# Rotary rotation of the even step by transfers within SBUF, with products and sums moved to GpSimd, and a constant folded into the exponentials

**Trace summary.** How to read it: one execution, slowest core, us unless ns; L and a number is a source line. 1 busy time by engine, 2 the same in 40 slices (tenths; PEclk the granted TensorE clock), 3 DMA queues, 4 the chain that set the end, 5 groups by cost and what they waited for, 6 DMA issues and landing times. The chain is left out here.

```text
span 2580.2 us, 53001 instructions
## 1 busy us (share of the span) xinstructions
PE 2533.3 (98%) x19890; PEld 2241.4 (87%) x19890; DVE 1866.7 (72%) x3007; ACT 1273.0 (49%) x1755; POOL 383.0 (15%) x376
## 2 busy tenths in 40 slices
PE   8999999999999999999999999999999999999998
PEld 8988888788888888888888888888888888888887
DVE  6777777676665666666889999998666666666676
ACT  6444444455543444344565656565555334433445
POOL 0111111111110111001111222221111001100112
PEclk9999999999999999999999999999999999999999
DMA  7333333255555555555554454545555555555553
GB/s 264 103 117 117 108 127 109 92 180 179 182 192 187 188 188 186 194 181 195 163 195 165 161 173 157 173 146 196 174 184 195 185 190 181 193 191 183 186 172 131
DMA packets 66019, 437.65 MB, mean 170 GB/s; under 512 B 9456, under 2 KB 10864, under 8 KB 17904
## 3 DMA queue, kind: packets, MB, share of 16 engines
q1 hardware_dynamic: 62064, 435.31, 49.6%
q10 hardware_dynamic: 3840, 0.70, 0.1%
HBM read 433.88 MB, written 2.10 MB: 169 GB/s over the span
## 5 line engine op out<-in xcount | busy, mean ns | idle before, releaser
L314 DVE TENSOR_TENSOR w_low<-w_raw,w_high 128x1024 fp32r<-128x1024 f32 x840 | 1061.6, 1266 | 370.2 <-ACT w_high L309 361.8
L309 ACT ACTIVATE w_high<-w_raw 128x1024 fp32r<-128x1024 f32 x839 | 885.6, 1059 | 867.0 <-PE acc L359 854.5
L324 PE MATMUL acc<-h_split,w_high 128*128 128x512 f32 x3840 | 978.6, 394 | 6.2 <-DVE arena L381 5.1
L324 PEld LDWEIGHTS acc<-h_split,w_high 128*128 128x128 f32 x3840 | 689.2, 189 | 129.5 <-issue 5.4
L359 PEld LDWEIGHTS acc<-h_split,w_low 128*128 128x128 f32 x4576 | 628.5, 191 | 39.9
L359 PE MATMUL acc<-h_split,w_low 128*128 128x256 f32 x4576 | 656.7, 282 | 0.0
L324 PE MATMUL acc<-mix_split,w_high 128*128 128x512 f32 x1904 | 484.9, 394 | 1.6 <-DVE x_residual L926 1.5
L324 PEld LDWEIGHTS acc<-mix_split,w_high 128*128 128x128 f32 x1904 | 340.1, 189 | 62.7 <-DVE x_residual L926 1.7
L487 POOL TENSOR_TENSOR arena<-arena,norm_scale 128x256 f32<-128x256 f32 x152 | 177.3, 1166 | 1418.1 <-DVE arena L381 1418.1
L359 PEld LDWEIGHTS acc<-mix_split,w_low 128*128 128x128 f32 x1904 | 263.1, 190 | 21.7 <-DVE w_low L314 0.6
L359 PE MATMUL acc<-mix_split,w_low 128*128 128x256 f32 x1904 | 269.8, 282 | 0.1
(11 more groups left out here) (277 smaller groups left out, 1540.6 us busy)
## 6 DMA issues: line engine op xcount, KB each, us to landing
w_raw<-w_gu SPq DMA_DIRECT2D x176, 1024.0 KB, 4.8
w_raw<-w_down SPq DMA_DIRECT2D x64, 1024.0 KB, 4.9
w_raw<-w_odd SPq DMA_DIRECT2D x64, 1024.0 KB, 4.9
w_raw<-w_even SPq DMA_DIRECT2D x49, 1024.0 KB, 5.0
w_raw<-w_down SPq DMA_DIRECT2D x32, 768.0 KB, 4.2
w_raw<-w_odd_out SPq DMA_DIRECT2D x12, 1024.0 KB, 5.0
w_raw<-w_even_out SPq DMA_DIRECT2D x10, 1024.0 KB, 4.8
w_raw<-w_even_out SPq DMA_DIRECT2D x6, 896.0 KB, 4.6
```

The costliest lines, as they stand in the source:

```text
L309: act.activation(wh[:, self.res, ks], raw[:, self.raw, ks], ACT.Copy).then_inc(high_done, 1)
L314: dve.tensor_tensor(wl[:, self.res, ks], raw[:, self.raw, ks], wh[:, self.res, ks].bitcast(F32), ALU.subtract).then_inc(low_done, 1)
L324: pe.matmul(acc[self.acc][:, 0:2 * T], wh[:, self.res, k], flat(both), start=k == 0, stop=stop)
```

**Starting point.**

| what | value |
|---|---|
| time, median of 3 runs | 2582.98 us (2582.31 to 2583.99) |
| profiled execution: time / span | 2582.0 us / 2580.2 us |
| TensorE products busy | 2533.3 us, 98% |
| TensorE weight loads busy | 2241.4 us, 87% |
| VectorE busy | 1866.7 us, 72% |
| ScalarE busy | 1273.0 us, 49% |
| GpSimd busy | 383.0 us, 15% |
| weights and rest read | 433.88 MB, 169 GB/s |
| mean granted TensorE clock | 0.997 |

**Reference program.**

```python
def partial_rope(x, cos, sin):
    half = ROPE_DIM // 2                                   # 8
    x1, x2, xp = x[..., :half], x[..., half:ROPE_DIM], x[..., ROPE_DIM:]
    return jnp.concatenate([x1 * cos - x2 * sin, x2 * cos + x1 * sin, xp], axis=-1)

def rwkv7_time_mix(p, mu, w0, w_up, a0, a_up, g_up, k_k, k_a, r_k, ln_w, ln_b):
    ...
    w_log = -jax.nn.softplus(-(w0 + jnp.tanh(wl) @ w_up)) - 0.5
    decay = jnp.exp(-jnp.exp(w_log))                       # = exp(-exp(-0.5) * sigmoid(...))
    a = jax.nn.sigmoid(a0 + al @ a_up)
    kk = heads(k * k_k)
    kk = kk / jnp.maximum(jnp.linalg.norm(kk, axis=-1, keepdims=True), 1e-12)
    k = k * (1.0 + (a - 1.0) * k_a)
    ...                                                    # recurrence over the tokens
    bonus = (jnp.sum(r_h * k_h * r_k, axis=-1, keepdims=True) * v_h)
    return ((yn + bonus) * g)
```

**Modification.** The product with `rot` is gone. Four transfers per step, issued by ScalarE behind its two sigmoids, copy the 8-row pieces of `aqk` to the swapped rows of `aro`, whose other rows are set to zero once; the sign goes into the table of sines. GpSimd multiplies by the sines, adds to the product with the cosines, and also forms the bonus term `rkb` in two products instead of VectorE's one instruction. The factor -exp(-0.5) is no longer multiplied onto `lw`, but given to the exponentials as their scale and to the two bias columns. The product of `xm[:, 1]` with the key weight is folded into a later instruction. VectorE forms `xm` in the order k, v, r instead of k, r, v.

```diff
@@ constants
-            c[r:r + 8, C_SIN:C_SIN + T] = np.sin(ang)
+            c[r:r + 8, C_SIN:C_SIN + T] = np.sin(ang) if half else -np.sin(ang)
@@ GpSimd, even_step
                 for c in range(2):
                     pool.tensor_tensor(qk[:, c], aqk[:, c], cst[:, C_COS:C_COS + T], ALU.mult).then_inc(S["at_cos"], 1)
+                pool.wait_ge(S["rw_xr"], j + 1)
+                pool.wait_ge(S["rw_par"], 32 * j + 32)
+                pool.tensor_tensor(rkb, xm[:, 0], pj[:, P_RK:P_RK + 1].broadcast_to([P, T]), ALU.mult).then_inc(S["rw_rk"], 1)
+                pool.wait_ge(S["at_rot"], 64 * j + 64)
+                for c in range(2):
+                    pool.tensor_tensor(aro[:, c], aro[:, c], cst[:, C_SIN:C_SIN + T], ALU.mult).then_inc(S["at_sin"], 1)
+                for c in range(2):
+                    pool.wait_ge(S["at_cos"], 2 * j + c + 1)
+                    pool.wait_ge(S["at_sin"], 2 * j + c + 1)
+                    pool.tensor_tensor(qk[:, c], qk[:, c], aro[:, c], ALU.add).then_inc(S["at_qk"], 1)
+                pool.wait_ge(S["rw_prep"], 7 * j + 3)
+                pool.wait_ge(S["rw_rk"], 2 * j + 1)
+                pool.tensor_tensor(rkb, rkb, d3[:, 0], ALU.mult).then_inc(S["rw_rk"], 1)
                 pool.wait_ge(S["rw_L"], 4 * j + 4)
@@ ScalarE, even_step
                 act.activation(ag, bank(0)[:, 0:T], ACT.Sigmoid, bias=pj[:, P_A0:P_A0 + 1]).then_inc(S["rw_a"], 1)
+                act.wait_ge(evac_done, 6 * j + 9)
+                act.wait_ge(S["at_zero"], 1)
+                if j > 0:
+                    act.wait_ge(S["at_qk"], 2 * j)
+                for r in (0, 64):
+                    for to, at in ((r, r + 8), (r + 8, r)):
+                        act.dma_start(aro[to:to + 8], aqk[at:at + 8]).then_inc(S["at_rot"], 16)
                 act.wait_ge(S["rw_xv"], j + 1)
                 act.activation(d3[:, 2], xm[:, 1], ACT.Square, scale=pj[:, P_KK:P_KK + 1]).then_inc(S["rw_sq"], 1)
...
-                    act.activation(e1[:, c], b_sum[:, c], ACT.Exp, bias=nbm[:, c:c + 1]).then_inc(S["rw_e1"], 1)
-                    act.activation(e2[:, c], b_sum[:, c, 1:], ACT.Exp, bias=pbm[:, c:c + 1], scale=-1.0).then_inc(S["rw_e2"], 1)
+                    act.activation(e1[:, c], b_sum[:, c], ACT.Exp, bias=nbm[:, c:c + 1], scale=NEG_EXP_HALF).then_inc(S["rw_e1"], 1)
+                    act.activation(e2[:, c], b_sum[:, c, 1:], ACT.Exp, bias=pbm[:, c:c + 1], scale=-NEG_EXP_HALF).then_inc(S["rw_e2"], 1)
@@ VectorE, once
+            dve.memset(aro, 0.0).then_inc(S["at_zero"], 1)
@@ VectorE, even_step
-                for c, name in ((1, "rw_xk"), (0, "rw_xr"), (2, "rw_xv")):
+                for c, name in ((1, "rw_xk"), (2, "rw_xv"), (0, "rw_xr")):
...
                 dve.wait_ge(S["rw_sig"], j + 1)
-                dve.tensor_scalar(lw, lw, NEG_EXP_HALF, None, ALU.mult).then_inc(S["rw_prep"], 1)
-                waits(dve, j + 1, "rw_xk", "rw_xr", "rw_xv")
-                dve.tensor_scalar(d3[:, 1], xm[:, 1], pj[:, P_KK:P_KK + 1], None, ALU.mult).then_inc(S["rw_kk"], 1)
...
-                dve.tensor_scalar(nbm, mid, -1.0, None, ALU.mult).then_inc(S["rw_mid"], 1)
-                dve.tensor_scalar(pbm, mid, 1.0, None, ALU.mult).then_inc(S["rw_mid"], 1)
+                dve.tensor_scalar(nbm, mid, -NEG_EXP_HALF, None, ALU.mult).then_inc(S["rw_mid"], 1)
+                dve.tensor_scalar(pbm, mid, NEG_EXP_HALF, None, ALU.mult).then_inc(S["rw_mid"], 1)
...
-                dve.tensor_tensor(d3[:, 1], d3[:, 1], otmp, ALU.mult).then_inc(S["rw_prep"], 1)
+                dve.scalar_tensor_tensor(d3[:, 1], xm[:, 1], pj[:, P_KK:P_KK + 1], otmp, ALU.mult, ALU.mult).then_inc(S["rw_kk"], 1)
...
-                dve.scalar_tensor_tensor(rkb, xm[:, 0], pj[:, P_RK:P_RK + 1], d3[:, 0], ALU.mult, ALU.mult).then_inc(S["rw_rk"], 1)
...
-                dve.wait_ge(S["at_rot"], j + 1)
-                dve.tensor_tensor(aro, bank(3).rearrange("p (a b) -> p a b", a=2), bc(cst[:, C_SIN:C_SIN + T], 2), ALU.mult).then_inc(S["at_sin"], 1)
-                dve.wait_ge(S["at_sin"], j + 1)
-                dve.wait_ge(S["at_cos"], 2 * j + 2)
-                dve.tensor_tensor(qk, qk, aro, ALU.add).then_inc(S["at_qk"], 1)
@@ TensorE, even_step
-                pe.wait_ge(evac_done, 6 * j + 9)
-                pe.matmul(bank(3), rot, flat(aqk), start=True, stop=True).then_inc(S["at_rot"], 1)
                 dense(16)
...
-                waits(pe, j + 1, "at_sin", "rw_ssmax")
+                waits(pe, j + 1, "rw_ssmax")
...
-                waits(pe, j + 1, "at_qk")
+                pe.wait_ge(S["at_qk"], 2 * j + 2)
...
+                pe.wait_ge(S["rw_rk"], 2 * j + 2)
                 pe.matmul(bank(0)[:, 0:T], head_ones, rkb, start=True, stop=True).then_inc(S["rw_bonus"], 1)
```

More of the change, by code:

```diff
@@ L29 @@
 LOG_SHIFT = 24
-C_ONES, C_HEAD, C_ROT = 0, 128, 256
-C_ID = 384
+C_ONES, C_HEAD = 0, 128
+C_ID = 256
 C_TRI = C_ID + P
@@ L60, in shape_constants @@
     c[:, C_HEAD:C_HEAD + P] = (i[:, None] // 64 == i[None, :] // 64)
[L61 to L64, removed]
     s, t = i[:, None], i[None, :]
@@ L221, in build @@
         head_ones = cst[:, C_HEAD:C_HEAD + P]
-        rot = cst[:, C_ROT:C_ROT + P]
         def half_mask(l):
@@ L274, in build @@
             "rw_sum rw_g rw_out rw_end",
-            "at_rot at_sin at_cos at_qk at_s at_sm at_mx at_nb at_p at_rc at_w0 at_w at_wT at_wt at_vT at_vn at_o at_ss at_ln",
+            "at_zero at_rot at_sin at_cos at_qk at_s at_sm at_mx at_nb at_p at_rc at_w0 at_w at_wT at_wt at_vT at_vn at_o at_ss at_ln",
             "at_rs at_on at_oT at_out at_end",
@@ L637, in even_step @@
                 if more:
-                    waits(act, j + 1, "rw_rk", "rw_t1", "rw_kk", "rw_sq", "rw_a")
+                    waits(act, j + 1, "rw_t1", "rw_kk", "rw_sq", "rw_a")
+                    act.wait_ge(S["rw_rk"], 2 * j + 1)
                     act.dma_start(wa, wa_up[j + 1]).then_inc(S["rw_par"], 16)
@@ L939, in evacuate @@
                     elif u in (3, 4):
-                        dve.wait_ge(S["at_rot"], j + 1)
+                        dve.wait_ge(S["at_rot"], 64 * (j + 1))
                         dve.wait_ge(S["at_cos"], 2 * j + 2)
@@ L949, in even_step @@
                 dve.tensor_tensor(d3, r3[:, :, 0:T], r3[:, :, 1:], ALU.subtract).then_inc(S["rw_prep"], 1)
-                dve.wait_ge(S["rw_prep"], 9 * j + 2)
-                for c, name in ((1, "rw_xk"), (0, "rw_xr"), (2, "rw_xv")):
+                dve.wait_ge(S["rw_prep"], 7 * j + 2)
+                for c, name in ((1, "rw_xk"), (2, "rw_xv"), (0, "rw_xr")):
                     dve.scalar_tensor_tensor(xm[:, c], d3[:, c], pj[:, P_MU + c:P_MU + c + 1], r3[:, c, 1:],
@@ L955, in even_step @@
                 dve.wait_ge(S["rw_sig"], j + 1)
-                dve.tensor_scalar(lw, lw, NEG_EXP_HALF, None, ALU.mult).then_inc(S["rw_prep"], 1)
-                waits(dve, j + 1, "rw_xk", "rw_xr", "rw_xv")
-                dve.tensor_scalar(d3[:, 1], xm[:, 1], pj[:, P_KK:P_KK + 1], None, ALU.mult).then_inc(S["rw_kk"], 1)
-                dve.wait_ge(S["rw_prep"], 9 * j + 3)
                 for c in range(2):
@@ L971, in even_step @@
                 dve.wait_ge(S["rw_a"], j + 1)
-                dve.wait_ge(S["rw_prep"], 9 * j + 1)
+                dve.wait_ge(S["rw_prep"], 7 * j + 1)
                 dve.tensor_scalar(d3[:, 0], ag, pj[:, P_KA:P_KA + 1], omka, ALU.mult, ALU.add).then_inc(S["rw_t1"], 1)
                 dve.wait_ge(S["rw_t1"], j + 1)
+                waits(dve, j + 1, "rw_xk", "rw_xr", "rw_xv")
                 dve.tensor_tensor(d3[:, 0], d3[:, 0], xm[:, 1], ALU.mult).then_inc(S["rw_prep"], 1)
-                dve.wait_ge(S["rw_prep"], 9 * j + 4)
+                dve.wait_ge(S["rw_prep"], 7 * j + 3)
                 low(3)
@@ L981, in even_step @@
                 dve.tensor_tensor(AR[:, :, 1], xm[:, 0].rearrange("p (c t) -> p c t", c=2), e1[:, :, 1:], ALU.mult).then_inc(S["rw_rt"], 1)
-                waits(dve, j + 1, "rw_rn", "rw_kk")
+                waits(dve, j + 1, "rw_rn")
                 dve.tensor_tensor(otmp, rn, rn, ALU.mult).then_inc(S["rw_prep"], 1)
-                dve.wait_ge(S["rw_prep"], 9 * j + 5)
+                dve.wait_ge(S["rw_prep"], 7 * j + 4)
                 dve.scalar_tensor_tensor(otmp, otmp, -0.5, d3[:, 2], ALU.mult, ALU.mult).then_inc(S["rw_prep"], 1)
-                dve.wait_ge(S["rw_prep"], 9 * j + 6)
+                dve.wait_ge(S["rw_prep"], 7 * j + 5)
                 dve.scalar_tensor_tensor(otmp, otmp, 1.5, rn, ALU.add, ALU.mult).then_inc(S["rw_prep"], 1)
-                dve.wait_ge(S["rw_prep"], 9 * j + 7)
-                dve.tensor_tensor(d3[:, 1], d3[:, 1], otmp, ALU.mult).then_inc(S["rw_prep"], 1)
-                dve.wait_ge(S["rw_prep"], 9 * j + 8)
+                dve.wait_ge(S["rw_prep"], 7 * j + 6)
+                dve.scalar_tensor_tensor(d3[:, 1], xm[:, 1], pj[:, P_KK:P_KK + 1], otmp, ALU.mult, ALU.mult).then_inc(S["rw_kk"], 1)
+                dve.wait_ge(S["rw_kk"], j + 1)
```

(2 more changed lines are left out.)

**Effect.** Run time went up by 0.68%.

The changed kernel takes 2601.18 us (2600.33 to 2603.98), the kernel before 2583.48 us (2582.31 to 2584.45): 17.7 us slower, a ratio of 1.0068 with a 95% interval of 1.0056 to 1.0080. The profiled execution after the change took 2603.98 us at a mean granted TensorE clock of 0.991 (0.997 before).

What follows compares the result with a forecast made beforehand. TensorE, 98% busy, was taken as the bound, losing time where it waits for VectorE. The chain's -0.6 to +0.2 us a step, likeliest -0.1, made about -1 us over eight steps: 2581.8 us, range 2575.5 to 2587.

Steps and rivals of the forecast that it cites:

- GpSimd's new work lies off the path: GpSimd's sums in the even steps: eight products make 10 us, ready at about 130, before the attention scores want them.
- A GpSimd product costs 1.24 us: GpSimd in the even steps: about 1.24 us per product, read from the profile before; eight make 10 us.
- TensorE only arrives earlier and waits: At the first RWKV products (L1399) TensorE arrives about a microsecond earlier without the rotation matmuls and waits there.
- the chain through ScalarE and VectorE counts: ScalarE's Square through table load, weight copies, exponentials and normaliser, then VectorE ops to L996, sets when L1399 starts.
- The Square moves by -0.4 to +0.4 us through the four issues: ScalarE ahead of the Square: four transfer issues, 1.8 us at 0.45 us each, in a gap of 1.44 us.
- the chain by -0.6 to +0.2 us a step: Path to L1399: Square's shift plus L985 starting 0.2 us earlier; over eight steps -5 to +2 us.
- The rival: Even steps: GpSimd's six added operations slow VectorE's chain or ScalarE's issues take longer, 1 us a step, 2590 us; slower 0.15.

**Why the prediction was wrong.**

**Main cause.** The change gives GpSimd six more products and sums per even step, all with operands in SBUF, and five of them run exactly while VectorE prepares the tensors that TensorE's first RWKV products wait for. VectorE's own products with two SBUF inputs took 0.85 to 0.96 us there instead of 0.42, a weight split among them 1.65 us instead of 1.23, and TensorE's wait grew from 3.8 to 21.3 us over the eight steps. Starting the same GpSimd work (all but the first bonus product) only behind that chain, with one more wait, brought the kernel from 2601.18 to 2581.74 us, level with the 2583 to 2584 us of before; giving the work back to VectorE brought 2580.54 us. The transfers within SBUF stayed in both, so they are not the cause. The sixth operation, the first bonus product, runs earlier: it stretched one of VectorE's scans from 0.40 to 0.81 us in seven of the eight steps, which the 0.64 us of VectorE instructions that were removed there cover.

Step by step:

1. *GpSimd's new work lies off the path.* This step failed. It was judged by whether GpSimd's results come in time, which they do: in one step the last sum was there at 189.76 us, and the products just ahead of the attention scores began at 199.94 us. But an engine can set the time without anybody waiting for its result. No semaphore ties the two VectorE products of the keys and of `xm[:, 0]` with the exponentials (`bk[:, 1]`, `AR[:, :, 1]`) to GpSimd, and still they took 0.96 us instead of 0.42, one in all eight steps and the other in six. In that step each ended 0.29 us after the GpSimd instruction beside it (190.05 against 189.76 us, 190.93 against 190.64 us). Both engines lose: the sums took 1.30 us beside these products and 0.72 us elsewhere. A VectorE instruction with its input from PSUM, in the middle of GpSimd's sine products, kept its 0.42 us. In the Trainium skill, "SBUF — State Buffer", section "Who interferes with whom", it is said that a VectorE instruction with two SBUF inputs contends with a GpSimd instruction that reads SBUF, and that whichever issues second waits until the first is done. The trace agrees: the weight split that started 0.26 us before a GpSimd product took its usual 1.21 us (and that product 1.53 us), the one that started 0.35 us after a GpSimd sum took 1.65 us. Two SBUF inputs were not needed, though: VectorE's instruction with one tensor from SBUF took 0.50 us instead of 0.41 in that step, and 0.98 us beside a GpSimd sum in the first step.

2. *A GpSimd product costs 1.24 us.* The number was right in the profile of before, but it was already the price of a collision: of those two cosine products, the first (1.53 us) ran beside a weight split, the second (0.98 us) beside another VectorE product of two SBUF tensors. GpSimd products and sums that VectorE did not hold up took 0.61 to 0.73 us. The profile of before thus held the sign of the cause.

3. *TensorE only arrives earlier and waits; the chain through ScalarE and VectorE counts.* Right. Without the rotation product TensorE reached that place 13.05 us behind the step's first product instead of 13.91 us, 0.86 us earlier, in all steps but the last, which gained nothing: 6.0 us over the eight. With the products and sums on VectorE and the rotation product gone, TensorE waited 8.2 us there instead of 3.8, and little of the 6.0 us came back: 0.9988 of the time before.

4. *The Square moves by -0.4 to +0.4 us through the four issues, the chain by -0.6 to +0.2 us a step.* The part on ScalarE was right: counted from the step's first TensorE product, the Square came 0.21 to 0.38 us earlier in seven of the eight steps (in the first it came later), and the path from it to the normaliser took 5.95 us before and after in these. The term for the chain was mis-sized, because VectorE's part of it held only what was removed: from the Square to its last instruction it became 1.8 to 2.0 us longer (11.08 against 9.25 us in one step), not shorter, and in the usual step it ended 1.6 us later instead of at most 0.2. (The prediction also counted six VectorE instructions behind the normaliser; there are seven, and their 3.1 us was read rightly.)

5. *The rival was named, with 2590 us.* "GpSimd slows VectorE's chain, 1 us a step" was the right mechanism. It was given too little chance and sized too small, for two reasons: the chain lost 1.8 us a step from the Square on, and the wait that this made was followed by a slower TensorE, which the prediction did not have.

6. *What was missing: the clock.* In one step TensorE stood 2.76 us and then ran at 1.2 GHz for about 3 us, and the stretch from the first to the second group of RWKV products took 5.87 us instead of 4.46. In six of the eight steps it was longer by 1.4 to 2.6 us, at a granted clock of 0.57 to 0.72. With the wait filled by two useless products it took 4.39 to 4.47 us in all eight, and the kernel 2595.14 us, about 6 us less. Before the change the usual wait was 0.3 us and the clock stayed up there.

The sum, for the two profiled executions, whose spans are 2580.2 and 2601.8 us: the wait grew by 17.5 us and TensorE reached it 6.0 us earlier, so the first RWKV products came 11.6 us later over the eight steps (the terms are rounded); the slower stretches behind them add 10.8 us. That is 22.4 us for a difference of 21.6. The profiled execution after the change was the slowest of four, with a mean clock of 0.991; the others took 2600.33 to 2601.51 us at 0.993 and 0.994, so of the median loss of 17.7 us the clock's part is nearer to the 6 us that the useless products gave back. The stretches of those other executions were not traced.

**What to carry to other kernels.**

Before work is moved to GpSimd, ask what VectorE does at that moment: here products of two SBUF tensors on both engines stretched each other (an instruction with one such input was not spared, one with its input from PSUM was), and if VectorE's are on the path to TensorE, it is lost time even though nobody waits for GpSimd. Choose the moment, not only the engine: one more wait that held the same work back until the chain was through took away the whole loss of 17.7 us. A TensorE wait can cost more than itself: behind most of the waits of 2.75 to 3.31 us the clock fell, which cost another 1.4 to 2.6 us each time.

**What was unexpected of the hardware.**

- Behind TensorE waits of 2.75 to 2.77 us the clock fell to 1.2 GHz in five steps of six, in most for about 3 us; in the profiled execution the mean clock over stretches of 60 us within the even steps lay between 0.94 and 1.00. With the products and sums back on VectorE it fell once behind a wait of 1.97 us, while the kernel before had one wait of 1.78 us without it.
- Filling 1.88 us of that wait with useless products left 1.04 us of waiting and the clock stayed at full there in that step, and the kernel became faster by doing more.
- Four transfers issued on ScalarE's queue, 2.75 us of issue time in all (0.83, 0.63 and 1.29 us for the last two), cost nothing that counted. In one step the first was issued while ScalarE still split weights (180.03 against 179.87 us for the start of the split), and the last ended 0.05 us ahead of the Square (182.84 and 182.89 us). The Square's input had been ready since 182.66 us, so here the issues held it for 0.2 us, of the 0.4 us that VectorE's new order had given it. In the first step the Square came 2.6 us later than before, and with GpSimd's work moved behind the chain TensorE still waited only 0.35 us in that step.
